# The first pair of units of a kernel on the unnormed input, with the root applied to its products

### Which function is being tuned?

```python
mod = jax.nn.silu(c) @ w_ada + b_ada
sh1, sc1, gt1, sh2, sc2, gt2, sh3, sc3, gt3 = jnp.split(mod[:, None, :], 9, axis=-1)

h = _rmsnorm(x, g_ffn1) * (1 + sc1) + sh1
x = x + 0.5 * gt1 * _swiglu(h, w1_gate, w1_up, w1_down)

h = _rmsnorm(x, g_mix) * (1 + sc2) + sh2
z = h @ w_in
# two mixers, w_out, then the same with sh3, sc3, gt3, w2_*; a last RMSNorm

def _rmsnorm(x, g):
    y = x * lax.rsqrt(jnp.mean(x * x, axis=-1, keepdims=True) + EPS)
    return y * g

def _swiglu(h, w_gate, w_up, w_down):
    return (jax.nn.silu(h @ w_gate) * (h @ w_up)) @ w_down
```

### What does the change do?

Units 0 and 1 are formed on x times the scale, without the root (`start_unnormed`, `start_product`), with the shift as two more columns (`T:T+2`). VectorE multiplies their products by the root (`late`), and the part from the shift is added in the Silu's bias and in the product of gate and up (`hidden_start`). The normed tiles overwrite the unnormed ones, each when unit 1 has used its tile, and units 2 and 3 run on them as a pair in the `aux` banks. The four rows, their columns and the products are put in a new order on all engines. The pairs of adaptive rows on VectorE come one step later: the first after hidden tile 1, the last beside the last output chunk; loads of hidden units go one step ahead of them, and all column weights must have landed before the load of `cond_all` is issued.

```diff
@@ sync
+                if n == 1:
+                    load_hidden(1)
+                    load_hidden(2)
+                    with sp.Fori(1, NF - 2) as p:
+                        load_hidden(p + 2)
+                        load_pair(p)
...
+            for n in range(KD):
+                sp.wait_ge(units_in[n], 16)
             sp.dma_start(cond_all[:, :, :].rearrange("p s k -> p (s k)"), I["cond_row"].to_broadcast([P, 2 * D])).then_inc(cond_row_in, 16)
@@ scalar
+            def row_copy(n):
+                act.wait_ge(row_made, n + 1)
+                act.activation(start_row[:, n % 2, :], aux[:, 2 + n % 2, :], ACT.Copy).then_inc(row_kept, 1)
+            def start_unnormed(k):
+                act.wait_ge(start_scaled, k // 2 + 1)
+                for sample, cols in enumerate((slice(0, NPROMPT), slice(NPROMPT, T))):
+                    ins = act.activation(h_hi[:, k, cols], x[:, k, cols], ACT.Copy, scale=mod[:, KD + k, sample:sample + 1])
+                ins.then_inc(start_rounded, 1)
+            def start_normed(k):
+                act.wait_ge(scaled, k + 1)
+                if k < KD - 1:
+                    act.wait_ge(start_used, k + 1)
+                else:
+                    act.wait_ge(used, 2 + CREDIT)
+                shifted_tile(k, 0)
+            row_copy(0)
+            act.preload_act_table(ACT.Sqrt)
+            start_unnormed(0)
+            start_unnormed(1)
+            rms(0)
+            row_copy(1)
+            round_next(0)
+            start_unnormed(2)
+            start_unnormed(3)
+            round_next(1)
+            row_copy(2)
+            start_normed(0)
+            start_normed(1)
+            start_unnormed(4)
+            start_unnormed(5)
+            row_copy(3)
+            start_normed(2)
+            start_normed(3)
+            start_unnormed(6)
+            start_unnormed(7)
+            round_next(2)
+            start_normed(4)
+            start_normed(5)
+            start_normed(6)
+            round_next(3)
+            start_normed(7)
@@ tensor
+            def start_product(b, k):
+                if k == 0:
+                    pe.wait_ge(split, b + 1 + CREDIT)
+                pe.wait_ge(start_ready, k + 1)
+                pe.wait_ge(start_shift, k // 2 + 1)
+                for m, (w, a) in enumerate(((w_hi, h_hi), (w_hi, h_lo), (w_lo, h_hi))):
+                    for half, cols in enumerate((slice(0, HALF), slice(HALF, T + 2))):
+                        ins = pe.matmul(acc[:, 2 * b + half, 0:HALF + 2 * half], w[:, b, k, :], a[:, k, cols],
+                                        start=k == 0 and m == 0, stop=k == KD - 1 and m == 2)
...
             start_rows(0)
+            start_columns(0)
+            start_rows(1)
+            pe.wait_ge(shift_ready, 1)
             mean_square(0)
-            start_rows(1)
-            start_columns(0)
             start_columns(1)
+            for k in range(4):
+                start_product(0, k)
             start_rows(2)
+            start_product(1, 0)
+            start_product(1, 1)
             start_columns(2)
+            start_rows(3)
+            start_product(1, 2)
+            start_product(1, 3)
+            start_columns(3)
+            for k in range(4, KD):
+                start_product(0, k)
+            for k in range(4, KD):
+                start_product(1, k)
             ffn(1, FFN1, DOWN1)
@@ vector
+                def hidden_start():
+                    late(0, 1 + CREDIT, tmp_a[:, 0, :], column=0, signal=start_late)
+                    late(1, 2 + CREDIT, tmp_a[:, 1, :], column=1, signal=start_late)
+                    vec.wait_ge(start_late, 2)
+                    vec.wait_ge(silu_ready, 1 + SPARE)
+                    for sample, cols in enumerate((slice(0, NPROMPT), slice(NPROMPT, T))):
+                        ins = vec.scalar_tensor_tensor(tmp_a[:, 1, cols], tmp_a[:, 1, cols], from_shift[:, 1, sample:sample + 1],
+                                                       tmp_a[:, 0, cols], ALU.add, ALU.mult)
+                    ins.then_inc(g_full, 1)
+                    rounded_hidden(0)
...
@@ vector, start_mod
-                for k in (2 * n, 2 * n + 1):
-                    scaled_tile(0, k)
-                for k in (2 * n, 2 * n + 1):
-                    low_tile(0, k, 0)
+                settle(vec.tensor_copy(h_hi[:, units, T:T + 2], mod[:, units, :]))
+                vec.tensor_tensor(h_lo[:, units, T:T + 2], mod[:, units, :], h_hi[:, units, T:T + 2].bitcast(F32),
+                                  ALU.subtract).then_inc(start_shift, 1)
+                vec.wait_ge(start_scaled, n + 1)
+                for k in (2 * n, 2 * n + 1):
+                    vec.wait_ge(start_rounded, k + 1)
+                    for sample, cols in enumerate((slice(0, NPROMPT), slice(NPROMPT, T))):
+                        ins = vec.scalar_tensor_tensor(h_lo[:, k, cols], x[:, k, cols], mod[:, KD + k, sample:sample + 1],
+                                                       h_hi[:, k, cols].bitcast(F32), ALU.mult, ALU.subtract)
+                    ins.then_inc(start_ready, 1)
...
+            vec.wait_ge(small_in, 48)
+            start_mod(0)
             norm_rstd(0)
-            vec.wait_ge(small_in, 48)
-            for n in range(KD // 2):
-                start_mod(n)
+            start_mod(1)
+            scaled_tile(0, 0)
+            scaled_tile(0, 1)
+            low_tile(0, 0, 0)
+            scaled_tile(0, 2)
+            low_tile(0, 1, 0)
+            start_mod(2)
+            scaled_tile(0, 3)
+            low_tile(0, 2, 0)
+            scaled_tile(0, 4)
+            low_tile(0, 3, 0)
+            start_mod(3)
+            for k in range(5, KD + 1):
+                if k < KD:
+                    scaled_tile(0, k)
+                low_tile(0, k - 1, 0)
```

More of the change, by code:

```diff
@@ L211, in program @@
         unused_products = aux[:, 2:4, :]
-        scaled_x = tmp_a[:, 0, :], tmp_a[:, 1, :], sumsq[:, :]
+        scaled_x = tmp_b[:, 0, :], tmp_b[:, 1, :], sumsq[:, :]
         def tokens(a):
@@ L239, in program @@
         mod_ready, shift_ready = sem("mod_ready"), sem("shift_ready")
+        start_scaled, start_rounded, start_ready, start_used, start_shift, start_late = (
+            sem(n) for n in ("start_scaled", "start_rounded", "start_ready", "start_used", "start_shift", "start_late"))
         shift_column, xs_rounded, xs_ready, late_used, late_out = (
@@ L359, in load_ffn, with load_hidden @@
                 w_gate, w_up, w_down = I[f"w{n}_gate"], I[f"w{n}_up"], I[f"w{n}_down"]
-                with sp.Fori(1 if n == 1 else 0, NF) as f:
+                def load_hidden(f):
                     load(f * 2 + first, first % 2, w_gate[f])
                     load(f * 2 + (first + 1), (first + 1) % 2, w_up[f])
-                    if n == 1:
-                        load_pair(f)
+                if n == 1:
[5 more added lines that the diff above has]
+                else:
+                    with sp.Fori(0, NF) as f:
+                        load_hidden(f)
                 def load_down(i, j):
@@ L373, in load_ffn @@
                         if n == 1:
-                            load_pair(i * 2 + (NF + j))
+                            load_pair(i * 2 + (NF - 2 + j))
                 for j in range(2):
                     load_down(KD // 2 - 1, j)
+                    if n == 1:
+                        load_pair(KD + NF - 4 + j)
             sp.dma_start(cond[:, :, :], I["cond"]).then_inc(cond_in, 16)
@@ L560, in norm, with shifted_tile @@
                 act.preload_act_table(ACT.Sqrt)
-                if n:
-                    last_squares(n)
-                    unnormed(n, KD - 1)
+                last_squares(n)
+                unnormed(n, KD - 1)
                 rms(n)
                 first = Z0 if n == 1 else FFN2
-                if n:
-                    round_next(first + 2)
+                round_next(first + 2)
                 for k in range(KD):
[L569 to L576, removed]
+                    if k == 2:
                         round_next(first + 3)
                     act.wait_ge(scaled, KD * n + k + 1)
-                    if n and k < KD - 1:
+                    if k < KD - 1:
                         act.wait_ge(late_used, (KD - 1) * (n - 1) + k + 1)
-                    elif n:
+                    else:
                         act.wait_ge(used, first + 2 + CREDIT)
[L583 to L586, removed]
+                    shifted_tile(k, shift_at)
+            def shifted_tile(k, shift_at):
+                for s, cols in enumerate((slice(0, NPROMPT), slice(NPROMPT, T))):
+                    ins = act.activation(h_hi[:, k, cols], scaled_x[k % 3][:, cols], ACT.Identity,
+                                         bias=mod[:, shift_at + k, s:s + 1])
+                ins.then_inc(shifted, 1)
             def ffn(n, first, down_first, next_size):
@@ L595, in silu, with silu_corrected @@
```

(82 more changed lines are left out.)

### What does the profiler show before the change?

The page is one execution under the profiler, slowest core; times in us unless marked ns, Lnnn a source line. Parts: engine busy times, 40 slices in busy tenths (PEclk is TensorE's granted clock), DMA queues, the critical chain, the costliest instruction groups (busy, mean ns, idle before and its releaser), DMA issues.

```text
span 1230.1 us, 22107 instructions
## 1 busy us (share of the span) xinstructions
PE 1178.4 (96%) x8695; PEld 1116.8 (91%) x8695; DVE 728.4 (59%) x1104; ACT 362.4 (29%) x574; POOL 422.7 (34%) x202
## 2 busy tenths in 40 slices
PE   4999999999999998999989989989999999999996
PEld 1899999999999998898866669989999999999996
DVE  5898888888775627486787369783323233222215
ACT  4422222112122224565334254342212222111112
POOL 1244443444343432332212023333334333333333
PEclk8899999999999998999997899999999999999999
DMA  9455454454344433222210012222222222222323
GB/s 373 167 175 173 167 170 156 157 174 161 122 153 143 124 92 121 60 67 63 70 59 1 6 39 69 69 69 86 85 82 74 82 85 85 70 80 75 90 76 99
DMA packets 40306, 131.32 MB, mean 107 GB/s; under 512 B 4976, under 2 KB 8192, under 8 KB 38976
## 3 DMA queue, kind: packets, MB, share of 16 engines
q1 hardware_dynamic: 40256, 130.63, 32.9%
HBM read 127.25 MB, written 3.36 MB: 106 GB/s over the span
## 4 chain that ended last, share of the span: by engine, by line
PE 85%; issue 5%; DVE 4%; POOL 2%; DMA 2%; ACT 1%; SPq 0%; DVEq 0%; POOLq 0%; ACTq 0%
PE acc L906 66%; PE acc L1246 8%; PE aux L928 2%; PE acc L947 1%; DMA ada_units<-w_ada_units_in 1%; POOL w_lo L450 1%; DVE h_lo L1494 1%; PE acc L1018 1%; PE aux L1150 1%; DVE top L1711 1%; PE acc L1280 1%; DVE score L1714 1%; PE aux L1181 1%; PE aux L1165 1%; PE acc L1313 1%
## 5 line engine op out<-in xcount | busy, mean ns | idle before, releaser
L450 POOL TENSOR_TENSOR w_lo<-raw,w_hi 128x1024 fp32r<-128x1024 f32 (+2 forms) x179 | 405.0, 2263 | 725.9 <-ACT w_hi L529 725.9
L529 ACT ACTIVATE w_hi<-raw 128x1024 fp32r<-128x1024 f32 (+2 forms) x179 | 173.3, 968 | 704.9 <-PE acc L906 635.3
L906 PE MATMUL acc<-h_hi,w_hi 128*128 128x288 f32 x1312 | 281.4, 296 | 1.6 <-POOL w_lo L450 1.4
L906 PE MATMUL acc<-h_hi,w_lo 128*128 128x288 f32 x1312 | 281.3, 295 | 0.0
L906 PE MATMUL acc<-h_lo,w_hi 128*128 128x288 f32 x1312 | 280.7, 295 | 0.0
L906 PEld LDWEIGHTS acc<-h_hi,w_hi 128*128 128x128 f32 x1312 | 211.2, 189 | 2.0 <-issue 1.6
L906 PEld LDWEIGHTS acc<-h_lo,w_hi 128*128 128x128 f32 x1312 | 211.3, 189 | 0.0
L906 PEld LDWEIGHTS acc<-h_hi,w_lo 128*128 128x128 f32 x1312 | 210.7, 188 | 0.0
L1535 DVE CUSTOM_DVE_ANT_0 aux<-ada,cond_all 128x1024 f32<-128x1024 f32 x112 | 191.5, 1710 | 21.8 <-issue 13.3
L1582 DVE TENSOR_TENSOR tmp_a<-tmp_a,acc 128x576 f32<-128x576 f32 x42 | 31.7, 754 | 190.4 <-PE acc L906 190.2
L906 PE MATMUL acc<-g_hi,w_lo 128*128 128x288 f32 x660 | 141.9, 296 | 0.0
(11 more groups left out here) (267 smaller groups left out, 1350.0 us busy)
## 6 DMA issues: line engine op xcount, KB each, us to landing
ada<-w_ada_rows_in SPq DMA_DIRECT2D x56, 512.0 KB, 3.5
raw<-w_gate_in SPq DMA_DIRECT2D x44, 512.0 KB, 3.8
raw<-w_up_in SPq DMA_DIRECT2D x44, 512.0 KB, 3.5
raw<-w_down_in SPq DMA_DIRECT2D x32, 384.0 KB, 3.2
raw<-w_in_in SPq DMA_DIRECT2D x21, 512.0 KB, 3.5
raw<-w_down_in SPq DMA_DIRECT2D x32, 320.0 KB, 2.9
ada_units<-w_ada_units_in SPq DMA_DIRECT2D x8, 1024.0 KB, 17.5
raw<-w_out_in SPq DMA_DIRECT2D x8, 512.0 KB, 3.5
```

What stands on the lines that cost most here:

```text
L450: pool.tensor_tensor(w_lo[:, slot, 0:nk, :], raw[:, slot, 0:nk, :], w_hi[:, slot, 0:nk, :].bitcast(F32), ALU.subtract).then_inc(split, 1)
L529: act.activation(w_hi[:, slot, 0:nk, :], raw[:, slot, 0:nk, :], ACT.Copy).then_inc(rounded, 1)
L906: ins = pe.matmul(acc[:, 2 * b + half, 0:HALF], w[:, slot, n, :], a(k)[:, HALF * half:HALF * (half + 1)], start=first and n == 0 and m == ...
```

### How long did it take before?

| | before |
|---|---|
| time, median of 3 (range) | 1232.92 us (1232.79 to 1235.39) |
| the profiled execution's own time | 1231.92 us |
| its span | 1230.1 us |
| TensorE matmul busy | 1178.4 us (96%) |
| VectorE busy | 728.4 us (59%) |
| ScalarE busy | 362.4 us (29%) |
| GpSimd busy | 422.7 us (34%) |
| chain that ended last, TensorE's share | 85% |
| granted TensorE clock, mean | 0.977 |

### Did it help?

The kernel needs nearly the same time, 0.49% more.

| | before | after |
|---|---|---|
| time, median of 9 runs each (range) | 1232.56 us (1229.67 to 1236.43) | 1238.27 us (1235.50 to 1241.65) |
| ratio to before, 95% interval | | 1.0049 (1.003 to 1.0069) |
| the profiled execution's own time | 1231.92 us | 1241.17 us |
| its span | 1230.1 us | 1239.4 us |
| VectorE busy | 728.4 us | 737.3 us |

The kernel became slower by 5.7 us in the medians. Executions of one kernel differ by several us here: stretches in which TensorE is granted half its clock fall differently from run to run.

The account below looks back on a forecast made before the run. Once TensorE is full, unit 4's start was taken to count: six products by 36.2 to 39 us plus 30.4 us gave 66.6 to 69.5 us, a 0.4 to 3.3 us loss. Forecast 1236.0 us, between 1232.0 and 1240.5.

Parts of the forecast that it names:

- the sum: At the start: six products end at 36.2 to 39 us, then 30.4 us until unit 4 starts at 66.6 to 69.5 us.
- somewhat more: Unit 4's start: a loss beyond 0.4 to 3.3 us if TensorE's idle stretches bring the half clock back; no size given.
- The fourth row's columns behind normed tiles 2 and 3: VectorE's order at the start: these columns come behind the low parts of those tiles; no size of its own.
- the later adaptive rows cost nothing: Adaptive rows on VectorE, one step later: they lie beside full TensorE stretches, so no cost.
- normed tiles 2 and 3 wait on products of unit 1: VectorE at the start: the low parts of these tiles wait for unit 1's products, holding the fourth row's columns; unsized.
- units 2 and 3 rounded early: At the start: both units are rounded early and run in the other PSUM banks; no size given.
- chain: After the first six products: normed tiles, columns, unnormed tiles, low parts and products take about 14 us.
- split: After that chain: rounding and splitting unit 2 takes 3.4 us.
- units 2 and 3: Last term before unit 4 starts: these two units take 12.8 us.
- Unit 0's split: At the start: done at about 29.2 us, against 26.0 us, its rounding behind the root and the second row copy.
- A pass of VectorE: At the start: every tile is made twice, scaled and low, each pass taking about 0.95 us.

Follow-up runs that it names:

- three places of that order undone: Changed kernel with third and fourth row and unnormed tiles 4-7 before normed tiles, units 2 and 3 rounded earlier, `cond_all`'s Silu later: 1232.92 us, ratio 1.0015.

### Why was the prediction right, and where its sum was short?

Predicted were 1236.0 us, slower, because the fourth row of column weights would stand behind the normed tiles on VectorE and the loop's first unit would start 0.4 to 3.3 us later. Measured were 1238.27 us (ratio 1.0049, 1.003 to 1.0069), inside the range, slower, and by that order; the size was short. That the time fell inside the range is in part luck: the sum put the start of the loop's first unit at 69.5 us at the latest ("somewhat more" at half clock), it came at 75.5 us, and the execution in which it did took 1241.17 us, above the range's end of 1240.5 us.

**The main cause.** The loop's first weight unit (unit 4) starts at 75.5 us instead of 66.2 us, and these 9.3 us are the whole difference of the two profiled executions (9.3 us of span). The change lets the first product start 2.0 us earlier (30.8 instead of 32.8 us) and pays with a second scaling, rounding and low part of every input tile. These passes stand in one order with the rows' columns and the roundings of the next units, and two of them collide with GpSimd's splits. With three places of that order undone and all the work kept, unit 4 started at 71.0 us and the kernel took 1232.92 us, against 1231.65 us of before beside it: 4.5 of the 9.3 us, about 1.7 us of half clock included. With the splits of units 2 and 3 also cut to an eighth, so that their low parts were mostly left out, unit 4 started at 65.8 us, as early as before. Of these 5.2 us 3.2 us lie behind unit 2's start, where TensorE's waits for tiles fell from 2.86 to 0.18 us; the rest is an earlier start of that execution (1.4 us) and the shorter split itself.

**What the prediction had right.** The fourth row's columns behind normed tiles 2 and 3: with the rows put first alone, its scale came 3.9 us earlier (45.65 against 49.55 us) and unit 4 2.8 us earlier, though the whole time (1236.99 us) shows no gain clear of its interval. That the later adaptive rows cost nothing: alone on the kernel before they gave 1227.58 us against 1231.52 us.

**What it had wrong on the way.**
- It had normed tiles 2 and 3 wait on products of unit 1. Such a wait shows at normed tile 0, where VectorE was idle for 2.68 us; at tiles 2 and 3 VectorE had no gap, and the row's columns stood behind its passes for 3.0 us (46.55 to 49.55 us).
- It had units 2 and 3 rounded early. They were rounded at 55.10 and 61.14 us, against 48.97 and 51.68 us before. It had read the rounding at 51.68 us as that of unit 2; it is unit 3's.

**The terms that were mis-sized.** The three terms behind the first pair's sixth product (chain, split, units 2 and 3) add up to 30.2 us, not 30.4 us.
- Unit 0's split was put at 29.2 us; it ended at 30.75 us (28.41 + 2.34).
- From the sixth product to unit 2's start the sum had 17.4 us (14 and 3.4); the trace has 19.0 us (39.7 to 58.7), of which about 1.7 us come from half the clock (0.79 granted over 50 to 58 us), behind a 3.56 us idle stretch.
- Units 2 and 3 were put at 12.8 us, as an uninterrupted pair; they took 16.9 us (58.68 to 75.54). The sum did not follow ScalarE's order past unit 2: unit 3's rounding stands behind normed tile 6, so TensorE waited 2.01 us for the split, and the half clock came back for another stretch. The prediction named that return only as "somewhat more". With the idle stretches filled by unread products both half-clock stretches went and unit 4 came 2.9 us earlier (beyond 1.0 us by which that execution was ahead), but the kernel still took 1235.49 us against 1231.52 us, so the clock is a consequence and not the main cause.
- A pass of VectorE was put at 0.95 us throughout. Beside a split it takes up to 3.1 us, and the trace of before had one of 2.29 us. In the changed kernel such a pass (2.27 us beside unit 2's split) stands ahead of normed tile 6, which waited 2.35 us for VectorE, and so ahead of unit 3's rounding. The Trainium skill, in "SBUF — State Buffer", section "Who interferes with whom", says that a VectorE instruction with two SBUF inputs contends with a GpSimd instruction that reads SBUF, and that the pair of ports which the two engines share is an exclusive lock. The traces agree: 3.07 us for two instructions beside a split of 2.44 us, 0.94 us for the same two without.

**Links that hide each other.** Moving unit 3's rounding alone ahead of normed tile 6 removed the 2.01 us wait and gave 1236.48 us: a wait of 2.28 us for unit 4's split took its place, since its rounding stands behind the Silu of the row conditioning, and the first update of x came at 348.3 us instead of 348.6 us.

**Where the rest went.** The profiled pair differs by 9.3 us and the medians by 5.7 us, since the profiled execution of after lies 2.9 us above its median and that of before 0.6 us below; what the start costs in a typical execution was not measured. The later adaptive rows, which are part of the change, alone gained 0.25% (0.1 to 0.4%), some 3 us; if they gain as much inside the change, the start alone costs more than the 5.7 us, which no run shows. Of that gain the trace places 1.3 us ahead of the first residual update; why the rest came along with fewer half-clock stretches in the mixers stays open. The orders and the collision were shown together, not each by itself: no run took the collision away and kept the change's orders.

### What carries over to other kernels?

A rewrite that takes one wait off a start is priced by following every engine's program order to the point from which the bottleneck runs full, past the first product that starts earlier. Links in such a chain hide each other: one turned alone moves the wait to the next, so undo them together before judging the idea. Work added to VectorE beside a GpSimd stream is priced at the blocked length, not at the length of a quiet stretch.

### What did the runs show of the hardware?

- Two VectorE instructions (512 and 64 columns, two SBUF tensors as inputs) take 0.94 us together; beside a GpSimd subtraction of 2.37 to 2.44 us, in the kernel with three orders undone, two such instructions take 3.05 to 3.07 us and end within 0.1 us of its end. In the pair of 3.07 us the first had begun 0.54 us before GpSimd and took its usual 0.74 us; the second, of 64 columns, took 2.41 us instead of 0.28 us. Here a pass cut in two was caught between its halves.
- Executions of one kernel on one chip differ by up to 11 us with the mean granted clock: with the idle stretches filled, 1234.63 us at 0.984 and 1245.75 us at 0.972. An idle stretch of 3.56 us ahead of a product was followed by products at half the clock (0.79 granted from 50 to 58 us, between the levels of 1.2 and 2.4 GHz); with matmuls in that stretch TensorE stayed at 2.4 GHz. Idle time was not followed by half clock each time: after a wait of 2.01 us in the changed kernel it was (0.58 from 66 to 70 us), after one of 2.22 us with the three orders undone it was not (1.00 from 58 to 62 us).
